# Attention in one two-block network: score products round three PSUM banks, modulation chunks in halves, and the first low weight parts of the sixth feed-forward call on GpSimd

### Which function is being tuned?

```python
def windowed_gqa_with_context(q, k, v, kc, vc, sink):
    ...
    s_loc = jnp.einsum('bnqkgd,bnjkd->bnkgqj', qb, kb).astype(jnp.float32) * scale
    s_loc = jnp.where(valid[None, :, None, None], s_loc, NEG_INF)
    s_ctx = jnp.einsum('bnqkgd,bckd->bnkgqc', qb, kc).astype(jnp.float32) * scale
    logits = jnp.concatenate([s_loc, s_ctx, sink_column(sink, s_loc.shape[:-1])], axis=-1)
    p = jax.nn.softmax(logits, axis=-1)
    ...
    out = jnp.einsum('bnkgqj,bnjkd->bnqkgd', p_loc, vb) + jnp.einsum('bnkgqc,bckd->bnqkgd', p_ctx, vc)

def context_gqa(qc, kc, vc, sink):
    s = jnp.einsum('bqkgd,bckd->bkgqc', qg, kc).astype(jnp.float32) * scale
    p = jax.nn.softmax(jnp.concatenate([s, sink_column(sink, s.shape[:-1])], axis=-1), axis=-1)[..., :C]
    out = jnp.einsum('bkgqc,bckd->bqkgd', p.astype(vc.dtype), vc)

def first_block(...):
    for i in range(DEPTH):
        mod_lat = jax.nn.silu(c) @ w_ada[i] + b_ada[i]
        mod_ctx = jax.nn.silu(c_ctx) @ w_ada[i] + b_ada[i]
        ...

def second_block(...):
    for l in range(DEPTH):
        h = h + HALF * _swiglu(_rmsnorm(h, ffn1_norm[l]), ffn1_w_in[l], ffn1_w_out[l])
        ...                                                # the mixer
        h = h + HALF * _swiglu(_rmsnorm(h, ffn2_norm[l]), ffn2_w_in[l], ffn2_w_out[l])
    return _rmsnorm(h, final_norm)
```

### What does the change do?

The two score products of all steps of a call go round three banks; the third is the accumulation bank that the modulation doesn't use in that call. The scores of a step wait only for the first exponential of the step before, and the small tile of maxima and sums has four rows. VectorE takes the maxima of step `w` in turn with the normalising of step `w - 1`, no longer that of the same step. TensorE's order in a step is: turn step `w - 1` (both halves of the pair), one half chunk of modulation, the scores of `w + 1`, the other half chunks, the values of `w - 1`; six half chunks are done in the first step, four of them ahead of the second pair of scores. Ahead of the sixth feed-forward call GpSimd makes both low parts of chunk 0 (VectorE made them before), and VectorE both of chunk 1 (GpSimd made one of them before).

```diff
+ADA_AHEAD = 6
-EARLY_SECOND = [2, 3, 5]
+EARLY_SECOND = [2, 3]
...
-        def ada_steps(l, which, w):
-            count = (ADA_STEP0, ADA_STEP1)[l]
+        def ada_halves(l, which, w):
+            total = 2 * (ADA_STEP0, ADA_STEP1)[l]
             first = ada_from[f"L{l}"] + which * ADA_STEP0
-            return range(first + count * w // PAIRS, first + count * (w + 1) // PAIRS)
+            upto = lambda n: 0 if n < 0 else ADA_AHEAD + (total - ADA_AHEAD) * n // (PAIRS - 1)
+            return [(first + i // 2, i % 2) for i in range(upto(w - 1), upto(w))]
+        def score_bank(l, which, s):
+            return (0, 1, 5 - ada_batch(l, which) % 2)[s % 3]
...
# GpSimd
                 if l:
-                    second_weights(5)
+                    c, t = chunk0["ffn5"], 5 * FT
+                    for part in range(2):
+                        pool.wait_ge(hi_a, 2 * t + part + 1)
+                        nc.gpsimd.tensor_tensor(w_lo[:, 0, part], ring_a[:, c % 2, part],
+                                                w_hi[:, 0, part].bitcast(F32), ALU.subtract)\
+                            .then_inc(a_used if part else second_low, 1)
...
# ScalarE, attention
                 for w in range(PAIRS + 2):
-                    if w < PAIRS:
-                        for kv in range(2):
+                    for kv in range(2):
+                        if w < PAIRS:
                             exps(w, kv)
-                        for kv in range(2):
                             sinks(w, kv)
-                    if 1 <= w <= PAIRS:
-                        for kv in range(2):
+                        if 1 <= w <= PAIRS:
                             turned(w - 1, kv)
...
# VectorE: ffn, attention, and ahead of the sixth call
+                    if call == 5:
+                        dve.wait_ge(a_used, chunk0["ffn5"] + 1)
                     rest_a(call, 1)
...
-                    if w < PAIRS:
-                        for kv in range(2):
+                    for kv in range(2):
+                        if w < PAIRS:
                             if which == 0:
                                 window(w, kv)
                             maximum(w, kv)
-                    if w < PAIRS:
-                        normalise(w, 0)
-                        normalise(w, 1)
-                    else:
-                        ada(ada_batch(l, which))
+                        if w:
+                            normalise(w - 1, kv)
+                ada(ada_batch(l, which))
...
-                if l + 1 < LAYERS:
-                    rest_a(5 + 2 * l, 0)
...
# TensorE, attention
                 def scores(w):
-                    pe.wait_ge(at_exp, call * 16 + 2 * w)
+                    if w == 1:
+                        pe.wait_ge(ada_free, ada_batch(l, which))
+                    if w:
+                        pe.wait_ge(at_exp, call * 16 + 2 * w - 1)
...
+                def modulation(some):
+                    for g, half in some:
+                        ada(g, (half,))
                 scores(0)
                 pe.wait_ge(fo_out, 2 * call + 2)
                 for w in range(PAIRS + 1):
+                    some = ada_halves(l, which, w) if w < PAIRS else []
+                    ahead = 1 if w else 4
                     if w:
-                        turn(w - 1)
-                    if w < PAIRS:
-                        for g in ada_steps(l, which, w):
-                            ada(g)
-                    else:
-                        ada_turn(ada_batch(l, which))
+                        turn(w - 1, 0)
+                        turn(w - 1, 1)
+                    modulation(some[:ahead])
                     if w + 1 < PAIRS:
                         scores(w + 1)
+                    modulation(some[ahead:])
+                    if w == PAIRS:
+                        ada_turn(ada_batch(l, which))
                     if w:
                         values(w - 1)
```

More of the change, by code:

```diff
@@ L276, in program @@
         pt = place(2, 4, P)
-        tiny = place(2, 8)
+        tiny = place(4, 8)
         top[0] = max(top[0], SPLIT)
@@ L841, in ffn @@
             def ffn(call, beside=None):
-                if call not in EARLY_SECOND + [1]:
+                if call not in EARLY_SECOND + [1, 5]:
                     round_a(call, 1)
@@ L909, in exps @@
                         act.wait_ge(at_pn, g - 1)
-                    nc.scalar.activation(probs[:, kv, 0:n_keys], ps[:, kv, 0:n_keys], ACT.Exp, scale=HD ** -0.5,
-                                         bias=tiny[:, kv, 1:2], accum_out=tiny[:, kv, 2:3]).then_inc(at_exp, 1)
+                    s = 2 * w + kv
+                    nc.scalar.activation(probs[:, kv, 0:n_keys], ps[:, score_bank(l, which, s), 0:n_keys], ACT.Exp,
+                                         scale=HD ** -0.5, bias=tiny[:, s % 4, 1:2],
+                                         accum_out=tiny[:, s % 4, 2:3]).then_inc(at_exp, 1)
                 def sinks(w, kv):
-                    h = kv * 4 + w % 4
-                    nc.scalar.activation(tiny[:, kv, 3:4], vcol("sink", l * 8 + h), ACT.Exp,
-                                         bias=tiny[:, kv, 1:2]).then_inc(at_snk, 1)
+                    h, r = kv * 4 + w % 4, (2 * w + kv) % 4
+                    nc.scalar.activation(tiny[:, r, 3:4], vcol("sink", l * 8 + h), ACT.Exp,
+                                         bias=tiny[:, r, 1:2]).then_inc(at_snk, 1)
                 def turned(w, kv):
@@ L1628, in window @@
                     dve.wait_ge(at_sc, call * 16 + 2 * w + kv + 1)
-                    far = ps[:, kv, (1 - blk) * P:(2 - blk) * P]
+                    far = ps[:, score_bank(l, which, 2 * w + kv), (1 - blk) * P:(2 - blk) * P]
                     nc.vector.tensor_tensor(far, far, const1("win")[:, blk * P:(blk + 1) * P], ALU.add)\
@@ L1633, in maximum @@
                 def maximum(w, kv):
-                    g, at = call * 16 + 2 * w + kv, l * 8 + kv * 4 + w % 4
+                    s, at = 2 * w + kv, l * 8 + kv * 4 + w % 4
+                    g, r = call * 16 + s, s % 4
                     if which == 0:
@@ L1639, in maximum @@
                         dve.wait_ge(at_sc, g + 1)
-                    nc.vector.reduce_max(tiny[:, kv, 0:1], ps[:, kv, 0:n_keys], AX_X).then_inc(at_mx, 1)
+                    nc.vector.reduce_max(tiny[:, r, 0:1], ps[:, score_bank(l, which, s), 0:n_keys], AX_X)\
+                        .then_inc(at_mx, 1)
                     dve.wait_ge(at_mx, g + 1)
-                    nc.vector.tensor_scalar(tiny[:, kv, 1:2], tiny[:, kv, 0:1], -HD ** -0.5, negsink[:, at:at + 1],
+                    nc.vector.tensor_scalar(tiny[:, r, 1:2], tiny[:, r, 0:1], -HD ** -0.5, negsink[:, at:at + 1],
                                             ALU.mult, ALU.min).then_inc(at_nm, 1)
                 def normalise(w, kv):
-                    g, r = call * 16 + 2 * w + kv, kv
+                    g, r = call * 16 + 2 * w + kv, (2 * w + kv) % 4
                     dve.wait_ge(at_exp, g + 1)
@@ L1655, in normalise @@
                         dve.wait_ge(at_tr, g - 1)
-                    nc.vector.tensor_scalar(pn[:, r, 0:n_keys], probs[:, r, 0:n_keys], tiny[:, r, 5:6], None,
+                    nc.vector.tensor_scalar(pn[:, kv, 0:n_keys], probs[:, kv, 0:n_keys], tiny[:, r, 5:6], None,
                                             ALU.mult).then_inc(at_pn, 1)
@@ L2249, in _, with ada @@
             pe.wait_ge(cs_ready, 1)
-            def ada(g):
+            def ada(g, halves=(0, 1)):
                 b, n, spare = batch_of(g), early_chunk(g), spare_chunk(g)
@@ L2265, in ada @@
                     tiles, done = ring_a[:, c % 2], a_used
-                if i == 0 and b >= 2:
+                if i == 0 and b >= 2 and 0 in halves:
                     pe.wait_ge(ada_free, b - 1)
                 to = STRIP - 2 - 2 * i
-                for k in range(KD):
+                for k in range(halves[0] * STRIPS, (halves[-1] + 1) * STRIPS):
                     strip = slice(k % STRIPS * STRIP, (k % STRIPS + 1) * STRIP)
@@ L2274, in ada @@
                                           skip_group_check=True)
-                mm.then_inc(done, 1)
+                if 1 in halves:
+                    mm.then_inc(done, 1)
             def ada_turn(b):
@@ L2630, in scores, with turn @@
                             raw[half, 1 + j, T + blk * P:T + (blk + 1) * P]
[L2631 to L2643, removed]
+                        nc.tensor.matmul(ps[:, score_bank(l, which, 2 * w + kv), 0:n_keys], q, keys[half, :],
+                                         start=True, stop=True).then_inc(at_sc, 1)
+                def turn(w, kv):
+                    g = call * 16 + 2 * w + kv
+                    pe.wait_ge(at_pn, g + 1)
+                    if g >= 2:
+                        pe.wait_ge(at_pt, g - 1)
+                    for b in range(n_keys // P):
```

(2 more changed lines are left out.)

### Where does the old version spend its time?

The page is one execution under the profiler, slowest core; times in us unless marked ns, Lnnn a source line. Parts: engine busy times, 40 slices in busy tenths (PEclk is TensorE's granted clock), DMA queues, the critical chain, the costliest instruction groups (busy, mean ns, idle before and its releaser), DMA issues.

```text
span 2392.5 us, 47436 instructions
## 1 busy us (share of the span) xinstructions
PE 2294.8 (96%) x19184; PEld 2057.0 (86%) x19184; DVE 1501.8 (63%) x2385; ACT 1047.8 (44%) x1638; POOL 310.7 (13%) x245
## 2 busy tenths in 40 slices
PE   7989999999998999899999999999999999999998
PEld 3858999999866899799898988999899988988997
DVE  3364566666545766666667555766766668565665
ACT  3254643543335533433455434433533464435333
POOL 0000000100000100100016327000100035345000
PEclk9999999999999999999999999999999998999999
DMA  7374545544355555354242224554454332225542
GB/s 293 135 274 174 219 169 185 185 166 178 114 212 220 185 184 184 141 186 185 104 164 96 89 73 169 206 185 182 164 184 180 122 132 72 90 84 200 186 184 103
DMA packets 65657, 392.27 MB, mean 164 GB/s; under 512 B 7280, under 2 KB 7536, under 8 KB 28272
## 3 DMA queue, kind: packets, MB, share of 16 engines
q1 hardware_dynamic: 64224, 383.81, 43.4%
q10 hardware_dynamic: 1008, 4.91, 0.5%
q0 software_dynamic: 288, 1.57, 0.2%
HBM read 389.22 MB, written 1.05 MB: 163 GB/s over the span
## 4 chain that ended last, share of the span: by engine, by line
PE 83%; DVE 8%; issue 3%; ACT 3%; POOL 2%; DMA 1%; SPq 0%; DVEq 0%; POOLq 0%; ACTq 0%
PE ps L2400 20%; PE ps L2402 10%; PE ps L2348 8%; PE ps L2349 8%; PE ps L2350 8%; PE ps L2354 4%; PE ps L2359 4%; PE ps L2355 4%; PE ps L2486 2%; PE ps L2922 2%; POOL t_lo L715 2%; PE ps L3063 1%; PE ps L2501 1%; DMA work<-in_wa 1%; DVE work L1640 1%
## 5 line engine op out<-in xcount | busy, mean ns | idle before, releaser
L2400 PE MATMUL ps<-h_parts,w_hi 128*128 128x512 f32 x2000 | 711.8, 398 | 1.5 <-DVE w_lo L1529 1.3
L2402 PE MATMUL ps<-h_parts,w_lo 128*128 128x256 f32 x2000 | 561.7, 281 | 0.0
L2400 PEld LDWEIGHTS ps<-h_parts,w_hi 128*128 128x128 f32 x2000 | 376.0, 188 | 89.2 <-DVE w_lo L1529 1.7
L2402 PEld LDWEIGHTS ps<-h_parts,w_lo 128*128 128x128 f32 x2000 | 378.0, 189 | 0.0
L1529 DVE TENSOR_TENSOR w_lo<-ring_a,w_hi 128x1024 fp32r<-128x1024 f32 x302 | 357.6, 1225 | 11.4 <-ACT w_hi L818 11.2
L2348 PE MATMUL ps<-hid_hi,d_hi 128*128 128x256 f32 x1232 | 349.0, 283 | 0.0
L2349 PE MATMUL ps<-hid_lo,d_hi 128*128 128x256 f32 x1232 | 348.8, 283 | 0.0
L2350 PE MATMUL ps<-hid_hi,d_lo 128*128 128x256 f32 x1232 | 348.6, 283 | 0.0
L852 ACT ACTIVATE sg<-sg 128x256 f32<-128x256 f32 x130 | 54.4, 418 | 654.2 <-DVE sg L1586 654.2
L818 ACT CAST w_hi<-ring_a 128x1024 fp32r<-128x1024 f32 x308 | 305.6, 1040 | 7.9 <-DMA ring_a<-in_wa 7.9
L1586 DVE TENSOR_REDUCE sg<-ps 128x256 f32<-128x512 f32 x130 | 89.8, 691 | 302.9 <-PE ps L2402 300.3
(11 more groups left out here) (399 smaller groups left out, 3843.0 us busy)
## 6 DMA issues: line engine op xcount, KB each, us to landing
ring_a<-in_wa SPq DMA_DIRECT2D x258, 1024.0 KB, 4.8
ring_d<-in_wd SPq DMA_DIRECT2D x154, 512.0 KB, 5.3
spares<-in_wa SPq DMA_DIRECT2D x16, 1024.0 KB, 6.5
ring_d<-in_wa SPq DMA_DIRECT2D x8, 1024.0 KB, 6.7
work<-in_wa SPq DMA_DIRECT2D x6, 1024.0 KB, 19.6
work<-in_small POOLq DMA_DIRECT2D x2, 768.0 KB, 4.6
c<-in_c ACTq DMA_DIRECT2D x1, 1045.0 KB, 7.0
x<-in_x ACTq DMA_DIRECT2D x1, 1024.0 KB, 12.6
```

What stands on the lines that cost most here:

```text
L2400: nc.tensor.matmul(out, w_hi[:, f % 2, part, k, :], h_parts[:, k], start=(k == 0), stop=False, skip_group_check=True)
L2402: mm = nc.tensor.matmul(out[:, 1, :], w_lo[:, f % 2, part, k, :], h_hi[:, k, :], start=False, stop=(k == KD - 1), skip_group_check=True)
```

### What were the times without the change?

| what | value |
|---|---|
| median of 3 runs | 2393.3 us (2390.47 to 2397.09) |
| profiled execution, its time and its span | 2394.27 us, 2392.5 us |
| busy share of the span: PE, DVE, ACT, POOL | 96%, 63%, 44%, 13% |
| mean granted TensorE clock | 0.984 of full speed |
| first and last pair of scores, latent call of layer 0 | start at 108.27 and 143.50 us |
| the same, context call of layer 0 | 160.2 and 185.7 us |
| the same, latent call of layer 1 | 696.5 and 733.5 us |
| mean of one low part of 128x1024 on VectorE (L1529, 302 of them) | 1225 ns |

### What happened to the run time?

Change in run time: +0.96%.

The changed kernel takes 2417.6 us (median of 4 runs, 2414.3 to 2419.5), against 2393.0 us (median of 4 runs): 24.6 us more, a ratio of 1.0096 with a 95% interval of 1.0083 to 1.0109. The direction was as forecast, the size was not: +11 us and at most 2411 us had been given. The profiled execution took 2414.30 us, the least of the changed kernel's runs, and its span of 2412.5 us is 20.0 us longer than that of before.

What follows compares the result with a forecast made beforehand. The prediction took attention's pace to be a loop between engines, with TensorE waiting inside it. Its terms, 5.2 + 3.6 + 3 - 0.8 = +11 us, gave 2404 us, with a range of 2395 to 2411 us.

Steps and rivals of the forecast that it cites:

- The direction: Whole kernel: slower, with a chance of 0.76; within 0.3% 0.16, faster by over 0.3% 0.08.
- The series of one step: Attention: 2.3 us of turning, half a chunk and first score product join VectorE's step in series; 6.3 us at most.
- The rounding down to 6.2: Attention step: 2.45 + 1.58 + 2.3 = 6.3 us at most, taken as about 6.2 us.
- The sum over the calls: Three attention calls lose 5.2 us (latent, layer 0), about 3.6 us (latent, layer 1) and about 3 us (context).
- the +3 us of the prediction: Context call: half-size scores, and low parts of the mix fill some of the new wait; about +3 us, an estimate.
- The sixth feed-forward call: Ahead of that call: TensorE's 2.0 us wait for x goes, VectorE's low part returns about 1.2 us; net -0.8 us.
- The counter-case: Attention: scores early enough that VectorE never waits, steps at TensorE's 4.7 us, about 8 us back, 2385 us; no separate chance.

### Why the prediction had the direction right and the size wrong

**The main cause.** Attention is called three times (latent queries of layer 0, context queries, latent queries of layer 1), each time in eight steps. The changed kernel takes 24.6 us more because VectorE normalises the probabilities of step w-1 only in step w, in turn with the maxima of w. TensorE, which runs its program in order, turns step w-1 before it issues the scores of w+1, and VectorE can't start its next step without those. So normalising, turning, half a chunk of modulation and a score product stand in series in every step: VectorE works for 4.03 us and then stands idle for 2.37 us, and a full step of the latent call of layer 0 lasts 6.40 us where it was 5.13. With VectorE's old order alone put back, all else of the change kept, the kernel took 2379.3 us, 38 us less than the changed kernel and 13 us less than the kernel before (ratio to it 0.9940, 0.9925 to 0.9955). Taken together, the third bank, the half chunks, the order of TensorE and ScalarE and the low weight parts on GpSimd thus gain when normalising doesn't lag; one by one they were not run.

**The series of one step: the mechanism right, the size a little short.** The prediction put 4.03 us of VectorE's work and about 2.3 us of turning, half a chunk and scores in line, 6.3 us at most, and reckoned with 6.2. The trace shows 4.03 and 2.37 us, in which turning is 0.59, the half chunk 0.57 and the score product until its release 1.16 us: 6.40 us, above that bound. With none and with three half chunks ahead of the scores a step lasted 5.84 and 7.26 us, as the series asks. The rounding down to 6.2 cost 0.2 us in each of the six full steps of a latent call, 1.2 us a call.

**The sum over the calls: the step that failed.** The prediction added 5.2, 3 and 3.6 us for the latent call of layer 0, the context call and the latent call of layer 1 (for the first, its own five steps of 1.1 us make 5.5). From first to last pair of scores they lost 8.1, 4.0 and 7.4 us, and another 2.7 us lies between the calls, for which it had no term. So the sum of 11 us was 9 us short of the 20.0 us between the profiles. By the steps of the traces, 2.4 us of that are the rounding to 6.2 us, 3.4 us the clock, 0.8 us the start of layer 1, 1.0 us the context call and 2.7 us the stretches between the calls, while the parts behind attention gave back 2.2 us where the sum had 0.8. Four things were left out of the sum or priced too low.

- The clock. In the latent call of layer 0 two steps last 7.16 and 7.23 us instead of 6.40: TensorE's granted clock was 0.57 of full speed over 4 us, most of them at the lower level of 1.2 GHz, and a pair of scores took 1.96 instead of 1.13 us. In the 4 us ahead of the fall TensorE had been busy for 2.14 us. This cost 1.6 us, and a fall in the call of layer 1 about 1.8 us in two steps. The kernel before has a fall in that call too (0.58 of full speed from 702 to 706 us), so the 1.8 us belong to the gap to the forecast, which had no term for the clock, and only in part to the growth of the call. The Trainium skill, "TensorE: Matmul & The Clock Gate", section "Part 1: The HAM clock gate (the "warmup" mystery)", says that the slow level is the default and activity lifts it; the trace agrees in so far as the fall came behind a stretch with little work. But from 114 to 118 us TensorE had been busy for less, 1.86 us, and the clock stayed at full speed; why it fell at the one place and not at the other stays open. Over the whole profiled span the mean granted clock is the same (0.984 before, 0.985 after), so for the kernel as a whole the clock is not the cause of the 20.0 us.
- The low parts of the mix. These are subtractions of VectorE that share a step with attention. The prediction let them fill some of VectorE's wait in the context call. They came at its end instead: VectorE waited 10.6 us in seven steps for the rounding that they need, as ScalarE rounds the mix behind its copy of the probabilities that TensorE has just turned. The scores would have held VectorE nearly as long: in a step they were done at 190.20 us, and the first maximum, behind the low part, began at 190.46. So the low parts add about 0.2 us a step to the series, an estimate from these two times, and over the call they come to roughly the 1.0 us by which the +3 us of the prediction fell short. With the scores moved ahead of turning, the latent call of layer 0 came down to 4.75 us a step, but the context call rose from 4.50 to 5.27 us a step with 15.3 us of such waits, and the kernel took 2406.1 us. With VectorE's old order alone put back no low part waited.
- The start of layer 1. Its first full step lasted 8.06 us, of which 0.76 us is a low part and the wait for it, ahead of the window (0.90 us more is the low clock named above); the prediction had no term for it.
- The stretches between the calls. From the last scores of the first call to the second call they grew by 0.8 us, and from those of the second to the third by 1.9 us. With VectorE's old order alone put back they were 0.2 and 0.1 us longer than in the kernel before, so most of this too comes with the lag; by which instructions was not followed.

**The sixth feed-forward call: right in sign and nearly in size.** The prediction took 2.0 us off for TensorE's wait on x and gave 1.2 us back for the low part that VectorE takes over, -0.8 us net. From the first sum of squares to the second tile, 13.32 us became 12.15 us: -1.2 us, mainly since TensorE waited for only 0.64 us of the return. This is read from the two traces alone; no run had this part by itself.

**The counter-case: it didn't come with this change.** As the strongest way to a faster kernel the prediction had named scores that come early enough for VectorE never to wait for them, at 2385 us. The kernel with VectorE's old order put back is that case: in its latent call of layer 0 VectorE waited 0.3 us for scores, once, the three calls gave back 12.4 us where the prediction reckoned with 8, and it took 2379.3 us.

**What stays open.** The profiles differ by 20.0 us, the medians by 24.6 us. The profiled execution of the changed kernel is the least of its runs and has the highest clock of them (0.985 against 0.982 and 0.983 in the others), which fits the difference but doesn't show where in those runs it lies. Of the 2.2 us that the parts behind attention gave back, 1.2 us lie ahead of the sixth feed-forward call; the other 1.0 us was not followed.

### What carries over to other kernels?

Before moving an operation one step later in a pipeline, follow, engine by engine, what is queued behind its consumer: engines that run their programs in order turn a lag on one of them into a wait on all if the next step's input is issued behind the lagging operand. If the lag is wanted, issue the next input first, and look for other results, here the low parts of the mix, that come down the lagging branch: here the scores ahead of turning took only 11.5 of the 24.6 us back, while no lag at all gave 38. And price the steps of each call by its own rows: the call with extra operations in its step did not behave like the one that was measured.

### What did the runs show of the hardware?

GpSimd and VectorE held each other up on fp32 subtractions. Two low parts of 128x1024 on VectorE took 4.55 us in the kernel before while GpSimd made one of its own (first fence), where two undisturbed ones take 2.35 us in the changed kernel; there GpSimd makes two in 4.77 us (second fence), 2.4 us each, where the one took 2.88 us:

```profile
1681.42 4.55 DVE L1529 TENSOR_TENSOR w_lo<-ring_a,w_hi 128x1024 fp32r<-128x1024 f32 x2
1682.01 2.88 POOL L690 TENSOR_TENSOR w_lo<-ring_a,w_hi 128x1024 fp32r<-128x1024 f32 x1 [184.50 <-ACT w_hi L818]
```
```profile
1700.53 4.77 POOL L728 TENSOR_TENSOR w_lo<-ring_a,w_hi 128x1024 fp32r<-128x1024 f32 x2 [182.60 <-ACT w_hi L829]
...
1712.76 2.35 DVE L1540 TENSOR_TENSOR w_lo<-ring_a,w_hi 128x1024 fp32r<-128x1024 f32 x2
```

Of VectorE's two in the kernel before, the one that was running when GpSimd's began took 1.22 us, as undisturbed; the next took 3.42 us and ended at 1685.97 us, 1.08 us behind the end of GpSimd's own (1684.89 us). The Trainium skill, "Trainium Architecture — The Big Picture", section "What this means for kernel authors", says that these two engines share a pair of SBUF ports that is locked and not split. The trace agrees in order and amount: GpSimd's subtraction lost about 0.5 us, which is what was left of VectorE's first (to about 1682.6 us), and VectorE's second lost 2.2 us, about what was then left of GpSimd's. So moving both low parts to GpSimd freed VectorE of 4.55 us there, more than the 2.45 us that two of its mean length take.
